# Dense MLPs with weights stationary from the second chunk on: middle values come out already transposed

## The chip, the cores and the metric

The kernel runs on one core of one Trainium2 chip. The metric is the device time of one execution in microseconds (us), as the median of the timed runs. TensorE multiplies matrices, ScalarE and VectorE work elementwise, SyncE issues the weight loads from HBM, GpSimd issues some small ones.

## The reference

Two transformer blocks in sequence on 256 tokens of width 1024, all in float32. Each block has two layers. The first block's two layers each mix by three attentions and end in a dense MLP with a squared ReLU; the second block has retention and a dense SwiGLU MLP, then sparse attention and a mixture of eight experts. The change touches the three dense MLPs only:

```python
# first block, layers 0 and 1: w_ff1 is 1024 x 4096, w_ff2 is 4096 x 1024
ff = jnp.square(jax.nn.relu(hdn @ w_ff1[l])) @ w_ff2[l]
# second block, layer 0: ffn_w_in is 1024 x 2*2816, ffn_w_out is 2816 x 1024
f = swiglu(x, ffn_w_in[l // 2], ffn_w_out[l // 2])    # silu(gate) * up, times ffn_w_out
```

## The kernel before, in words

**Weights as a stream of units.** All large weights come in units of 128 partitions x 1024 floats (512 KB). SyncE loads a unit into one of four `raw` slots. ScalarE rounds it to the faster matmul format (`whi`, line 1391), VectorE subtracts the rounded value from the original (`wlo`, line 1984), and TensorE multiplies with both. ScalarE and VectorE split three units ahead of TensorE (`LEAD`), in rings of four slots. The tokens are split in the same way (`xh`, `xl`), so each product has three terms: token high and token low with the high weights (line 467), token high with the low weights (line 473).

**Operand roles before.** In `unit`, a 128x128 block of the tokens (transposed: 128 model columns x 128 tokens) is the stationary operand, which TensorE loads ahead of each matmul, and the weights move past it, 512 columns at a time (256 for the SwiGLU first products). The result has tokens on the partitions. A unit of 512-column products is 12 matmuls (2 token tiles x 2 blocks x 3 terms); a SwiGLU first-product unit is 24 matmuls of 256 columns.

**The MLP loop.** The middle width is cut into chunks: 8 chunks of 512 for the squared ReLU (`RELU2`), 11 chunks of 256 for SwiGLU (256 gate and 256 up columns). A step, in `step` of the TensorE program, makes the first products of chunk s+1 (4 units, `step_in`, two parts of two units) and the second products of chunk s (`step_out`, 4 units for RELU2, 2 for SwiGLU). The second products need the middle values with the middle width on the partitions, so between the two parts of `step_in` TensorE transposes chunk s (`turn_hidden`, line 566: 8 transposes for RELU2, 4 for SwiGLU), ScalarE copies the result out rounded (line 1452), and VectorE makes the remainder (line 2074). The middle values themselves are made while the second products run: ScalarE activates the sums from PSUM banks 0 and 1 (`activate`, line 1632), VectorE multiplies (`make_hidden`, line 2258). The first chunk's first products are done tile by tile in `mlp`, from banks 4 and 5, and the second products gather in banks 2 to 5. After the last step the last chunk is transposed, and `last_out` does its second products one token tile at a time (lines 487 and 492), so that what follows can begin on tile 0.

**What sets the order.** Every engine runs its own written program; semaphores tie them together. `unit_used` frees a weight slot, `split_hi` and `split_lo` announce a split unit, `evac_act` and `evac_dve` announce that a chunk's PSUM banks were read, `t_ready`, `t_hi` and `t_lo` pass a transposed block through TensorE, ScalarE and VectorE. In the first block's MLPs, VectorE also sums modulation vectors for later layers between its splits, and TensorE adds them over the partitions (line 600). The SwiGLU loop is a hardware loop with two chunks in its body; the RELU2 steps are written out.

Of the kernel before, what the change touches and what calls it, by code (L numbers as in the profile page):

```python
# [20 lines left out]
F32 = mybir.dt.float32  # L21
# [3 lines left out]
ALU = mybir.AluOpType  # L25
ACT = mybir.ActivationFunctionType
AX = mybir.AxisListType.X

P = 128
S = 256  # L30
# [3 lines left out]
RING = 4  # L34
LEAD = 3
EXPERT_RING = 12
UROWS = 2
UCOLS = 512
USIZE = UROWS * UCOLS
# [21 lines left out]
RELU2, SWIGLU, EXPERT = (512, 4, 1, 2), (256, 4, 2, 2), (512, 8, 1, 1)  # L61
# [195 lines left out]
def program(nc, a, consts, decays, out):  # L257
    ctx = ExitStack()
    with ctx:
# [3 lines left out]
        def sem(name):  # L263
            return ctx.enter_context(nc.semaphore(name))
# [3 lines left out]
        whi = sb("whi", [P, RING, USIZE], F32R)  # L268
# [54 lines left out]
        t_ready = sem("t_ready")  # L323
        t_hi = sem("t_hi")
        t_lo = sem("t_lo")
        job_ready = sem("job_ready")
        job_act = sem("job_act")
        job_dve = sem("job_dve")
# [54 lines left out]
        k_cat = work[:, :, 0:768]  # L383
        act_tmp = att[:, 0:1024].rearrange("p (t n) -> p t n", t=NT)
        hidden = att[:, 1024:2048].rearrange("p (t n) -> p t n", t=NT)
        xth = yh[:, :, :].rearrange("p k s -> p (k s)").rearrange("p (t n) -> p t n", t=NT)
        xtl = yl[:, :, :].rearrange("p k s -> p (k s)").rearrange("p (t n) -> p t n", t=NT)
        cos_mla, sin_mla = rope_tab[:, :, 0:16], rope_tab[:, :, 16:32]
# [55 lines left out]
        def pe_program(pe, c):  # L444
# [126 lines left out]
            def turned(e):  # L571
                e.wait_ge(t_lo, c.at("t", 2))
# [267 lines left out]
            def own_attention(e):  # L840
# [4 lines left out]
                for i in range(NSA_STEPS + 2):  # L845
# [12 lines left out]
                    if i == 2:  # L858
                        cmp_turns(e)
                        cmp_outputs(e)  # L860

            def step_in(e, lhs, kind, part, pieces={}):

                wide, _, _, tiles = kind
                if kind is SWIGLU:
                    for i in range(2):
                        unit(e, lhs, tiles, 4 * i, (0, 1), wide, i == 0, i == 1, 4, part * wide)
                elif kind is EXPERT:
                    for i in range(4):  # L870
                        unit(e, lhs, tiles, i * UROWS, (part,), UCOLS, i == 0, i == 3)
                        for piece in pieces.get(part * 4 + i, ()):
                            piece(e)
                else:
                    for i in (2 * part, 2 * part + 1):
                        unit(e, lhs, tiles, i * UROWS, (0, 1), UCOLS, i == 0, i == 3)

            def step_out(e, hid, kind, last=False):

                wide, _, _, tiles = kind  # L880
                for kg in range(wide // 256):
                    for n in range(2):
                        unit(e, hid, tiles, kg * UROWS, (2 + n * tiles, 3 + n * tiles), UCOLS, False,
                             last and kg == wide // 256 - 1)

            def turn_hidden(e, kind):
                e.wait_ge(evac_dve, c.at("chunk", 2))
                if kind is RELU2:
                    e.wait_ge(job_dve, c.at("job_d", 1))
                turn(e, lambda t, b: hidden[:, t, b * P:(b + 1) * P], kind[0] // P, kind[3])  # L890
# [5 lines left out]
            def step(e, lhs, hid, kind, pieces={}, last=False, first=False):  # L896

                if first:
                    e.wait_ge(evac_act, c.at("chunk", 1))
                    e.wait_ge(evac_dve, c.at("chunk", 1))  # L900
                else:
                    chunks_read(e)
                step_in(e, lhs, kind, 0, pieces)
                turn_hidden(e, kind)
                step_in(e, lhs, kind, 1, pieces)
                if first:
                    clear_sums(e, kind)
                c.add("chunk")
                turned(e)
                step_out(e, hid, kind, last)  # L910

            def last_out(e, hid, kind):

                n_kg = kind[0] // 256
                by_tile(e, hid, [(kg * UROWS, (2 + 2 * n, 3 + 2 * n), UCOLS, False, kg == n_kg - 1, UROWS, 0)
                                 for n in range(2) for kg in range(n_kg)], tell=True)

            def mlp(e, src, lhs, hid, width, kind):
                wide, _, pair, tiles = kind
                steps = width // wide  # L920
                tile_turns(src, 0)(e)
                e.wait_ge(evac_act, c.at("chunk", 1))
                e.wait_ge(evac_dve, c.at("chunk", 1))
                if kind is SWIGLU:
                    group = [(4 * i, (4, 5), wide, i == 0, i == 1, 4, part * wide) for part in range(2) for i in range(2)]
                else:
                    group = [(i * UROWS, (4, 5), UCOLS, i == 0, i == 3, UROWS, 0) for i in range(4)]
                by_tile(e, lhs, group, from_turns(src, 1 if kind is SWIGLU else 2))
                c.add("chunk")
                step(e, lhs, hid, kind, first=True)  # L930
                if kind is RELU2:
                    for _ in range(steps - 2):
                        step(e, lhs, hid, kind)
                else:
                    def body(e, i):
                        for _ in range(pair):
                            step(e, lhs, hid, kind)
                    for _ in range((steps - 2) % pair):
                        step(e, lhs, hid, kind)
# [440 lines left out]
        def act_program(act, c):  # L1380
# [216 lines left out]
            def own_attention(e):  # L1597
# [26 lines left out]
                    jobs(e, own_prob_turns(plain, i - 1))  # L1624
                c.add("score", NSA_STEPS)

            def activate(e, kind, bank=0):

                wide, tiles = kind[0], kind[3]
                e.wait_ge(unit_used, c.at("unit", RING))  # L1630
                for t in range(tiles):
                    r = e.activation(act_tmp[:, t, 0:wide], ps[:, bank + t, 0:wide], ACT.Relu if kind is RELU2 else ACT.Silu)
                r.then_inc(evac_act, 1)

            def step(e, hi, kind, pieces={}):
                n = kind[1] // 2
                pass_units(e, n, pieces)
                turn(e, hi, kind[0] // P, kind[3])
                pass_units(e, n, pieces, n)
                c.add("chunk")  # L1640
                activate(e, kind)
                pass_units(e, kind[0] // P, pieces, 2 * n)

            def mlp(e, hi, width, kind, end):
                steps, pair = width // kind[0], kind[2]
                pass_units(e, kind[1], {0: [turn_second]})
                c.add("chunk")
                activate(e, kind, 4)

                if kind is RELU2:  # L1650
                    for _ in range(steps - 1):
                        step(e, hi, kind)
                else:
                    def body(e, i):
                        for _ in range(pair):
                            step(e, hi, kind)
                    loop(e, c, (steps - 1) // pair, body)
                    for _ in range((steps - 1) % pair):
                        step(e, hi, kind)
                turn(e, hi, kind[0] // P, kind[3])  # L1660
                end(e)

            def layer(e, l):
# [314 lines left out]
        def dve_program(dve, c):  # L1978
# [271 lines left out]
            def make_hidden(e, kind, bank=0):  # L2250
# [7 lines left out]
                    r = e.tensor_tensor(hidden[:, t, 0:wide], act_tmp[:, t, 0:wide], other, ALU.mult)  # L2258
                r.then_inc(evac_dve, 1)

            def step(e, hid, kind, pieces={}):
                n = kind[1] // 2
                pass_units(e, n, pieces)
                turn(e, hid[0], hid[1], kind[0] // P, kind[3])
                pass_units(e, n, pieces, n)
                c.add("chunk")
                make_hidden(e, kind)
                pass_units(e, kind[0] // P, pieces, 2 * n)

            def mlp(e, hid, width, kind, end):  # L2270
                steps, pair = width // kind[0], kind[2]
                pass_units(e, kind[1], {0: [turn_second]})
                c.add("chunk")
                make_hidden(e, kind, 4)

                if kind is RELU2:
                    for _ in range(steps - 1):
                        step(e, hid, kind)
                else:
                    def body(e, i):  # L2280
                        for _ in range(pair):
                            step(e, hid, kind)
                    loop(e, c, (steps - 1) // pair, body)
                    for _ in range((steps - 1) % pair):
                        step(e, hid, kind)
                turn(e, hid[0], hid[1], kind[0] // P, kind[3])
                end(e)

            def layer(e, l):
# [1243 lines left out]
```

## Time and profile before

| what | value |
|---|---|
| median of three runs | 2761.65 us (2756.85 to 2762.9) |
| profiled execution, span from first to last instruction | 2758.9 us; time outside the span is not recorded |
| TensorE busy | 2644.0 us, 96% (12868 matmuls, as many weight loads) |
| VectorE busy | 2100.1 us, 76% |
| ScalarE busy | 1607.0 us, 58% |
| chain of waits by engine | TensorE 84%, VectorE 8%, ScalarE 3%, DMA 2% |
| chain by line | L467 47%, L473 23%, L566 2% |
| ReLU² MLP loops | from 378 to 541 us and from 897 to 1057 us |
| SwiGLU MLP loop | from 1300 to 1475 us |

PE is TensorE, PEld its weight loads, DVE VectorE, ACT ScalarE, SP SyncE, POOL GpSimd. Matmuls overlap, so the duration of one says little; the chain of waits shows how long each group holds the end back. A line number is that of the source line that issued the instruction, often in a helper that several stages share.

### The profile page before, as it was taken

The numbers are of one execution on the slowest core, as the hardware profiler recorded it, in microseconds if no ns is written. First come the engines' busy times: TensorE is split into PE (matmuls) and PEld (weight loads), VectorE is DVE, ScalarE is ACT, GpSimd is POOL, SyncE is SP. The second block draws the span as 40 slices with busy tenths as digits, with TensorE's granted clock in tenths as the row PEclk, the third lists the DMA queues.
The fourth block names the chain that finished last, engine by engine and source line by source line (L and its number), as shares of the span: only waits on it lengthen the run. The fifth ranks groups of instructions, "written<-read, shape, count | busy, mean of one in ns | idle before, by whom it ended". The sixth has DMA issues, their size and how long they took to land.

```text
span 2758.9 us, 39587 instructions
## 1 busy us (share of the span) xinstructions
PE 2644.0 (96%) x12868; PEld 2143.1 (78%) x12868; DVE 2100.1 (76%) x2489; ACT 1607.0 (58%) x2100; POOL 21.5 (1%) x39
## 2 busy tenths in 40 slices
PE   7999999989998999999999988999999999999997
PEld 5778778777887787878997866788887888888875
DVE  6766677677667656866447765899989899999998
ACT  3556444456554444444444453777777777777776
POOL 0000000000000000000000000000000000000000
PEclk9999999999999999999999997999999999999999
DMA  8655568665554755545555403899999999999995
GB/s 317 221 199 176 168 222 264 206 216 188 190 170 150 238 180 198 181 137 172 183 181 168 157 1 139 301 364 332 362 330 358 338 346 352 330 363 333 364 352 211
DMA packets 190535, 666.00 MB, mean 241 GB/s; under 512 B 22880, under 2 KB 30688, under 8 KB 189776
## 3 DMA queue, kind: packets, MB, share of 16 engines
q1 hardware_dynamic: 186512, 647.66, 67.3%
q0 software_dynamic: 3904, 16.76, 1.9%
q8 instruction: 73, 1.20, 0.2%
q14 instruction: 46, 0.38, 0.0%
HBM read 663.29 MB, written 1.05 MB: 241 GB/s over the span
## 4 chain that ended last, share of the span: by engine, by line
PE 84%; DVE 8%; ACT 3%; DVEq 2%; DMA 2%; issue 1%; SPq 0%; ACTq 0%
PE ps L467 47%; PE ps L473 23%; PE ps L487 2%; DVE wlo L1984 2%; PE ps L566 2%; PE ps L492 1%; PE ps L1271 1%; DMA ada_raw<-in_w_ada 1%; ACT whi L1391 1%; PE ps L665 1%; DVE mod_sum L2008 1%; DMA proj<-in_w_ada 1%; PE ps L600 1%; DVE xl L2067 0%; PE ps L611 0%
## 5 line engine op out<-in xcount | busy, mean ns | idle before, releaser
L1984 DVE TENSOR_TENSOR wlo<-raw,whi 128x1024 fp32r<-128x1024 f32 x698 | 850.0, 1224 | 395.5 <-ACT whi L1391 384.4
L1391 ACT ACTIVATE whi<-raw 128x1024 fp32r<-128x1024 f32 x698 | 735.4, 1060 | 600.5 <-PE ps L473 533.2
L467 PE MATMUL ps<-whi,xh 128*128 128x512 f32 (+3 forms) x1248 | 448.9, 370 | 0.5 <-issue 0.5
L467 PE MATMUL ps<-whi,xl 128*128 128x512 f32 (+3 forms) x1248 | 437.4, 361 | 0.0
L467 PE MATMUL ps<-whi,gathered_hi 128*128 128x512 f32 x896 | 361.9, 404 | 2.6 <-DVE att L2258 1.8
L467 PE MATMUL ps<-whi,gathered_lo 128*128 128x512 f32 x896 | 355.7, 397 | 0.0
L473 PE MATMUL ps<-wlo,xh 128*128 128x512 f32 (+3 forms) x1248 | 292.4, 362 | 0.0
L473 PE MATMUL ps<-wlo,gathered_hi 128*128 128x512 f32 x896 | 282.8, 397 | 0.0
L467 PEld LDWEIGHTS ps<-whi,xh 128*128 128x128 f32 x1248 | 236.3, 189 | 40.5 <-issue 4.0
L467 PEld LDWEIGHTS ps<-whi,xl 128*128 128x128 f32 x1248 | 236.6, 190 | 35.5 <-issue 1.7
L467 PE MATMUL ps<-whi,yh 128*128 128x512 f32 (+2 forms) x592 | 237.7, 404 | 9.2 <-ACT proj L1431 5.3
L473 PEld LDWEIGHTS ps<-wlo,xh 128*128 128x128 f32 x1248 | 214.6, 190 | 37.7
L467 PE MATMUL ps<-whi,yl 128*128 128x512 f32 (+2 forms) x592 | 228.5, 389 | 0.0
L1984 DVE TENSOR_TENSOR wlo<-spare,whi 128x1024 fp32r<-128x1024 f32 x168 | 204.7, 1225 | 19.0 <-ACT whi L1391 17.6
L1984 DVE TENSOR_TENSOR wlo<-mod_b,whi 128x1024 fp32r<-128x1024 f32 x168 | 205.5, 1223 | 17.4 <-ACT whi L1391 12.4
L1391 ACT ACTIVATE whi<-spare 128x1024 fp32r<-128x1024 f32 x168 | 179.0, 1065 | 52.1 <-PE ps L473 52.1
L1391 ACT ACTIVATE whi<-mod_b 128x1024 fp32r<-128x1024 f32 x168 | 178.4, 1062 | 51.0 <-PE ps L473 50.6
L467 PEld LDWEIGHTS ps<-whi,gathered_hi 128*128 128x128 f32 x896 | 169.5, 189 | 40.5 <-issue 3.3
L473 PEld LDWEIGHTS ps<-wlo,gathered_hi 128*128 128x128 f32 x896 | 168.9, 189 | 41.0
L467 PEld LDWEIGHTS ps<-whi,gathered_lo 128*128 128x128 f32 x896 | 169.6, 189 | 37.2
L467 PE MATMUL ps<-whi,hidden_hi 128*128 128x512 f32 x448 | 178.5, 398 | 2.2 <-DVE hidden_lo L2074 1.3
L467 PE MATMUL ps<-whi,hidden_lo 128*128 128x512 f32 x448 | 177.1, 395 | 0.0
(424 smaller groups left out, 3556.2 us busy)
## 6 DMA issues: line engine op xcount, KB each, us to landing
raw<-in_moe_w_in SPq DMA_DIRECT2D x227, 512.0 KB, 5.0
spare<-in_moe_w_in SPq DMA_DIRECT2D x165, 512.0 KB, 5.4
mod_b<-in_moe_w_out SPq DMA_DIRECT2D x165, 512.0 KB, 5.3
raw<-in_w_ff SPq DMA_DIRECT2D x128, 512.0 KB, 4.3
raw<-in_w_in SPq DMA_DIRECT2D x96, 512.0 KB, 4.4
work<-in_moe_w_in SPq DMA_DIRECT2D x56, 512.0 KB, 5.2
work<-in_moe_w_out SPq DMA_DIRECT2D x56, 512.0 KB, 4.9
ada_raw<-in_w_ada SPq DMA_DIRECT2D x48, 512.0 KB, 4.5
```

The lines of the kernel that those rows point to most:

```text
L467: e.matmul(ps[0:lhs[2], banks[t], at:at + width], part[:, k0 + j, t * P:t * P + lhs[2]], whi[:, slot, w], start=first and j == 0 and part ...
L473: mm = e.matmul(ps[0:lhs[2], banks[t], at:at + width], lhs[0][:, k0 + j, t * P:t * P + lhs[2]], wlo[:, slot, w], start=False, stop=last an ...
L487: e.matmul(ps[:, bank, at:at + width], part[:, k0 + j, t * P:(t + 1) * P], whi[:, slot, w], start=first and j == 0 and part is lhs[0], sto ...
L492: mm = e.matmul(ps[:, bank, at:at + width], lhs[0][:, k0 + j, t * P:(t + 1) * P], wlo[:, slot, w], start=False, stop=last and j == blocks - 1)
L566: tr = e.transpose(ps[:, bank, (j * tiles + t) * P:(j * tiles + t + 1) * P], src(t, b + j), ident)
L600: e.matmul(ps[:, 7, :], k_("ones"), mod_sum[:, n % 2, :], start=True, stop=True).then_inc(mod_summed, 1)
L665: mm = e.matmul(ps[:, 4 + t, h * HD:(h + 1) * HD], side_pT[g][:, at:at + P], v(b, h), start=b == 0, stop=b == t)
L1271: mm = e.matmul(ps[:, bank, j * P:(j + 1) * P], part[:, t, k * P:(k + 1) * P], onehot[b][:, t, :], start=t == 0, stop=t == 1)
L1391: e.activation(whi[:, slot, :], src, ACT.Copy).then_inc(split_hi, 1)
L1984: e.tensor_tensor(wlo[:, slot, :], src, whi[:, slot, :].bitcast(F32), ALU.subtract).then_inc(split_lo, 1)
L2008: last = e.scalar_tensor_tensor(total, w[:, j, :], c_col[:, k:k + 1], total, ALU.mult, ALU.add)
```

## The change

From the second chunk of each dense MLP on, the first products swap the operand roles: a 128x128 block of the weights is stationary and all 256 tokens move (`column_unit`). The sums then come out with the middle width on the partitions, 128 middle columns x 256 tokens, two such blocks side by side in a PSUM bank. ScalarE and VectorE activate and multiply them as before (for SwiGLU now as one 128x512 instruction each), and what they make in `hidden_columns` is rounded by ScalarE straight into the tile that the second products read (`hidden_rounded`), with VectorE's remainder behind it (`hidden_remainder`). The transposes of these chunks are gone. As values are now rounded while the chunk before may still be read, the tile has two halves that take turns (`half`). New semaphores `part_hi` and `part_lo` announce the two parts; TensorE waits for `part_lo` (`parts_made`) where it waited for the transposes. The first chunk keeps the old form. The experts keep the old form throughout.

```diff
+            def column_unit(e, lhs, k0, region, first, last, blocks):
+                slot, _ = c.slot()
+                width = USIZE // blocks
+                e.wait_ge(split_hi, c.at("unit", 1))
+                for m in range(width // P):
+                    out_ = ps[:, (region + m) // 2, (region + m) % 2 * S:(region + m) % 2 * S + S]
+                    for j in range(blocks):
+                        w = slice(j * width + m * P, j * width + m * P + P)
+                        for part in lhs[:2]:
+                            e.matmul(out_, whi[:, slot, w], part[:, k0 + j, :],
+                                     start=first and j == 0 and m % 2 == 0 and part is lhs[0], stop=False)
+                e.wait_ge(split_lo, c.at("unit", RING + 1))
+                for m in range(width // P):
+                    ...
+                        mm = e.matmul(out_, wlo[:, slot, w], lhs[0][:, k0 + j, :], start=False,
+                                      stop=last and m % 2 == 1 and j == blocks - 1)
+                mm.then_inc(unit_used, 1)
+                ...
+            def columns_in(e, lhs, kind, part):
+                for i in range(2):
+                    if kind is SWIGLU:
+                        column_unit(e, lhs, 4 * i, 2 * part, i == 0, i == 1, 4)
+                    else:
+                        column_unit(e, lhs, 4 * part + 2 * i, 0, part == 0 and i == 0, part == 1 and i == 1, UROWS)
...
+            def parts_made(e):
+                c.add("part")
+                e.wait_ge(part_lo, c.at("part"))
...
                 step_in(e, lhs, kind, 0, pieces)
-                turn_hidden(e, kind)
+                if first or kind is EXPERT:
+                    turn_hidden(e, kind)
                 step_in(e, lhs, kind, 1, pieces)
                 if first:
                     clear_sums(e, kind)
                 c.add("chunk")
-                turned(e)
-                step_out(e, hid, kind, last)
+                if first or kind is EXPERT:
+                    turned(e)
+                else:
+                    parts_made(e)
+                step_out(e, hid, kind, last, half)
...
-                turn_hidden(e, kind)
-                turned(e)
-                last_out(e, hid, kind)
+                parts_made(e)
+                last_out(e, hid, kind, (steps - 1) % 2)
...
+            def activate_columns(e, kind):
+                if kind is RELU2:
+                    activate(e, kind)
+                    return
+                e.wait_ge(unit_used, c.at("unit", RING))
+                e.activation(act_tmp[:, 0, :], ps[:, 0, :], ACT.Silu).then_inc(evac_act, 1)
+            def hidden_rounded(e, hi, kind, half):
+                n = kind[0] // P
+                e.wait_ge(evac_dve, c.at("chunk", 2))
+                e.activation(hi[:, half * n:half * n + n, :], hidden_columns[:, 0:n, :], ACT.Copy).then_inc(part_hi, 1)
+            def column_step(e, hi, kind, half, first=False):
+                n = kind[1] // 2
+                pass_units(e, n)
+                if first:
+                    turn(e, hi, kind[0] // P, kind[3])
+                pass_units(e, n)
+                c.add("chunk")
+                activate_columns(e, kind)
+                pass_units(e, 1)
+                hidden_rounded(e, hi, kind, half)
+                pass_units(e, kind[0] // P - 1)
...
+            def hidden_remainder(e, hid, kind, half):
+                n = kind[0] // P
+                w = slice(half * n, half * n + n)
+                c.add("part")
+                e.wait_ge(part_hi, c.at("part"))
+                e.tensor_tensor(hid[1][:, w, :], hidden_columns[:, 0:n, :], hid[0][:, w, :].bitcast(F32),
+                                ALU.subtract).then_inc(part_lo, 1)
```

VectorE's `column_step` has the same order as ScalarE's, with `make_hidden_columns` and `hidden_remainder` in the two places. The hardware loops of ScalarE and VectorE run four times where they ran five, with one more step written out ahead of each.

## Rows read from the trace of the kernel before

**Rows 1.** The page, parts 1 and 2: TensorE's busy time, its granted clock by slice.
```profile
PE 2644.0 (96%) x12868; PEld 2143.1 (78%) x12868; DVE 2100.1 (76%) x2489; ACT 1607.0 (58%) x2100; POOL 21.5 (1%) x39
...
PEclk9999999999999999999999997999999999999999
```

**Rows 2.** Busy time by stretch (length, engines, clock, DMA), one ReLU², one SwiGLU step.
```profile
402.00:426.10 24.10, 24.10 (x109) 19.35 (x108) 18.44 (x22) 10.43 (x12) 0.00 (x0) 1.00 0.79 262
...
1318.60:1336.00 17.40, 17.40 (x126) 16.30 (x126) 8.80 (x9) 7.39 (x9) 0.00 (x0) 1.00 0.55 179
```

**Rows 3.** Chain of waits (start, us held, what), one ReLU² step to the next.
```profile
401.98 0.87 PE ps L566 x8
402.86 1.86 PE ps L467 x8
404.72 0.92 PE ps L473 x4
...
411.23 0.86 PE ps L600 x2
...
426.04 0.87 PE ps L566 x8
```

**Rows 4.** Chain of waits, one SwiGLU step to the next.
```profile
1324.30 0.44 PE ps L566 x4
1324.73 1.89 PE ps L467 x16
1326.62 0.95 PE ps L473 x8
...
1341.71 0.44 PE ps L566 x4
```

**Rows 5.** Timeline of TensorE (start, us, instruction), the last two router products.
```profile
1697.36 0.28 PE L1241 MATMUL ps<-xh,router_lo 128*8 128x256 f32 x1
1697.47 0.28 PE L1241 MATMUL ps<-xl,router_hi 128*8 128x256 f32 x1
```

**Rows 6.** Groups by line, SwiGLU loop (busy us, mean ns, idle before): weight loads.
```profile
L467 PEld LDWEIGHTS ps<-whi,xl 128*128 128x128 f32 x288 | 54.3, 188 | 0.4
```

**Rows 7.** Groups by line, ReLU² loop: split, activation and product.
```profile
L1984 DVE TENSOR_TENSOR wlo<-raw,whi 128x1024 fp32r<-128x1024 f32 x46 | 56.3, 1225 | 30.3 <-ACT whi L1391 29.2
L1391 ACT ACTIVATE whi<-raw 128x1024 fp32r<-128x1024 f32 x46 | 48.8, 1061 | 55.5 <-PE ps L473 55.5
...
L2258 DVE TENSOR_TENSOR att<-att 128x512 f32<-128x512 f32 x12 | 7.7, 686 | 1.5 <-ACT att L1632 1.5
...
L1632 ACT ACTIVATE att<-ps 128x512 f32<-128x512 f32 x12 | 6.5, 596 | 10.0 <-PE ps L473 10.0
```

**Rows 8.** Chain of waits, end of the first ReLU² MLP and of SwiGLU.
```profile
540.63 0.45 PE ps L566 x4
541.11 0.61 ACT yh L1452
541.74 1.30 DVE yl L2074 x2
543.08 1.19 PE ps L487 x4
...
1475.38 0.45 PE ps L566 x4
...
1477.23 1.19 PE ps L487 x4
```

**Rows 9.** Timeline of VectorE, end of SwiGLU: split, then eviction ([idle before it]).
```profile
1477.42 1.23 DVE L1984 TENSOR_TENSOR wlo<-raw,whi 128x1024 fp32r<-128x1024 f32 x1 [0.25 <-ACT whi L1391]
1479.04 0.69 DVE L2549 SCALAR_TENSOR_TENSOR x<-x,ps 128x512 f32<-128x512 f32 x1 [0.39 <-PE ps L492]
```

**Rows 10.** Busy time by stretch: after the first ReLU² MLP, after SwiGLU.
```profile
564.00:570.00 6.00, 5.89 (x22) 5.72 (x23) 2.57 (x4) 1.19 (x2) 0.00 (x0) 0.50 0.44 123
...
1488.00:1493.00 5.00, 4.21 (x12) 3.38 (x13) 4.52 (x9) 1.15 (x2) 0.00 (x0) 0.61 0.34 105
```

More of the change, by code:

```diff
@@ L325, in program @@
         t_lo = sem("t_lo")
+        part_hi = sem("part_hi")
+        part_lo = sem("part_lo")
         job_ready = sem("job_ready")
@@ L385, in program @@
         hidden = att[:, 1024:2048].rearrange("p (t n) -> p t n", t=NT)
+        hidden_columns = att[:, 1024:2048].rearrange("p (b s) -> p b s", b=4)
         xth = yh[:, :, :].rearrange("p k s -> p (k s)").rearrange("p (t n) -> p t n", t=NT)
@@ L860, in own_attention @@
                         cmp_outputs(e)
+            def column_unit(e, lhs, k0, region, first, last, blocks):
[11 more added lines that the diff above has]
+                for m in range(width // P):
+                    out_ = ps[:, (region + m) // 2, (region + m) % 2 * S:(region + m) % 2 * S + S]
+                    for j in range(blocks):
+                        w = slice(j * width + m * P, j * width + m * P + P)
+                        mm = e.matmul(out_, wlo[:, slot, w], lhs[0][:, k0 + j, :], start=False,
+                                      stop=last and m % 2 == 1 and j == blocks - 1)
+                mm.then_inc(unit_used, 1)
+                c.add("unit")
+                for piece in c.passed():
+                    piece(e)
+            def columns_in(e, lhs, kind, part):
[4 more added lines that the diff above has]
+                        column_unit(e, lhs, 4 * part + 2 * i, 0, part == 0 and i == 0, part == 1 and i == 1, UROWS)
             def step_in(e, lhs, kind, part, pieces={}):
                 wide, _, _, tiles = kind
[L866 to L869, printed above, removed]
+                if kind is EXPERT:
                     for i in range(4):
@@ L874, in step_in, with step_out @@
                 else:
-                    for i in (2 * part, 2 * part + 1):
-                        unit(e, lhs, tiles, i * UROWS, (0, 1), UCOLS, i == 0, i == 3)
-            def step_out(e, hid, kind, last=False):
+                    columns_in(e, lhs, kind, part)
+            def step_out(e, hid, kind, last=False, half=0):
                 wide, _, _, tiles = kind
@@ L882, in step_out @@
                     for n in range(2):
-                        unit(e, hid, tiles, kg * UROWS, (2 + n * tiles, 3 + n * tiles), UCOLS, False,
+                        unit(e, hid, tiles, half * wide // P + kg * UROWS, (2 + n * tiles, 3 + n * tiles), UCOLS, False,
                              last and kg == wide // 256 - 1)
@@ L894, in clear_sums, with step @@
                     e.matmul(ps[:, 2 + b, :], zero[0:1, 0:P], zero[0:1, :], start=True, stop=stop)
-            def step(e, lhs, hid, kind, pieces={}, last=False, first=False):
+            def parts_made(e):
+                c.add("part")
+                e.wait_ge(part_lo, c.at("part"))
+            def step(e, lhs, hid, kind, pieces={}, last=False, first=False, half=0):
                 if first:
@@ L908, in step, with last_out @@
                 c.add("chunk")
-                turned(e)
-                step_out(e, hid, kind, last)
-            def last_out(e, hid, kind):
+                if first or kind is EXPERT:
[3 more added lines that the diff above has]
+                step_out(e, hid, kind, last, half)
+            def last_out(e, hid, kind, half):
                 n_kg = kind[0] // 256
-                by_tile(e, hid, [(kg * UROWS, (2 + 2 * n, 3 + 2 * n), UCOLS, False, kg == n_kg - 1, UROWS, 0)
+                by_tile(e, hid, [(half * kind[0] // P + kg * UROWS, (2 + 2 * n, 3 + 2 * n), UCOLS, False, kg == n_kg - 1, UROWS, 0)
                                  for n in range(2) for kg in range(n_kg)], tell=True)
@@ L931, in mlp @@
                 if kind is RELU2:
-                    for _ in range(steps - 2):
-                        step(e, lhs, hid, kind)
+                    for s in range(1, steps - 1):
+                        step(e, lhs, hid, kind, half=s % 2)
                 else:
                     def body(e, i):
[L936 to L939, printed above, removed]
+                        for half in range(pair):
+                            step(e, lhs, hid, kind, half=half)
+                    step(e, lhs, hid, kind, half=1)
                     loop(e, c, (steps - 2) // pair, body)
-                turn_hidden(e, kind)
-                turned(e)
-                last_out(e, hid, kind)
+                parts_made(e)
+                last_out(e, hid, kind, (steps - 1) % 2)
             def layer(e, l):
@@ L1648, in mlp @@
                 activate(e, kind, 4)
+                column_step(e, hi, kind, 1, first=True)
                 if kind is RELU2:
-                    for _ in range(steps - 1):
-                        step(e, hi, kind)
+                    for s in range(2, steps):
+                        column_step(e, hi, kind, s % 2)
                 else:
                     def body(e, i):
[L1655 to L1660, printed above, removed]
+                        for half in (1, 0):
+                            column_step(e, hi, kind, half)
+                    column_step(e, hi, kind, 0)
+                    loop(e, c, (steps - 3) // pair, body)
                 end(e)
@@ L2259, in make_hidden, with make_hidden_columns, column_step @@
                 r.then_inc(evac_dve, 1)
+            def make_hidden_columns(e, kind):
+                if kind is RELU2:
+                    make_hidden(e, kind)
+                    return
+                e.wait_ge(evac_act, c.at("chunk", 2))
+                e.tensor_tensor(hidden[:, 0, :], act_tmp[:, 0, :], ps[:, 1, :], ALU.mult).then_inc(evac_dve, 1)
+            def hidden_remainder(e, hid, kind, half):
[5 more added lines that the diff above has]
+                                ALU.subtract).then_inc(part_lo, 1)
+            def column_step(e, hid, kind, half, first=False):
+                n = kind[1] // 2
+                pass_units(e, n)
+                if first:
+                    turn(e, hid[0], hid[1], kind[0] // P, kind[3])
+                pass_units(e, n)
+                c.add("chunk")
+                make_hidden_columns(e, kind)
+                pass_units(e, 1)
+                hidden_remainder(e, hid, kind, half)
+                pass_units(e, kind[0] // P - 1)
             def step(e, hid, kind, pieces={}):
@@ L2274, in mlp @@
                 make_hidden(e, kind, 4)
+                column_step(e, hid, kind, 1, first=True)
                 if kind is RELU2:
-                    for _ in range(steps - 1):
-                        step(e, hid, kind)
+                    for s in range(2, steps):
+                        column_step(e, hid, kind, s % 2)
                 else:
                     def body(e, i):
[L2281 to L2286, printed above, removed]
+                        for half in (1, 0):
+                            column_step(e, hid, kind, half)
+                    column_step(e, hid, kind, 0)
+                    loop(e, c, (steps - 3) // pair, body)
                 end(e)
```

## The prediction

> **What bounds the kernel now.** I read the page first: TensorE is busy 96% of the span and its clock line stands at 9 or more in all slices but one [rows 1]. A busy TensorE need not be a full one, so the next view was the busy time by stretch, for one ReLU² step and one SwiGLU step [rows 2]: there TensorE is busy for all of it at granted clock 1.00, VectorE for 18.44 of 24.10 us and 8.80 of 17.40, ScalarE for less. The waits of TensorE inside the MLP loops came back empty. So in the dense MLPs only what TensorE issues counts, and the chain of waits says how long each piece holds the chain [rows 3, 4].
>
> The reader should see two things in those rows. First, the matmuls overlap (one lasts some 400 ns), so the price is the pace: eight 512-column matmuls hold the chain 1.86 us, 232 ns each; sixteen of 256 columns hold it 1.89 us, 118 ns each. Second, the transposes of the middle values (L566) stand in the chain by themselves: 0.87 us for the eight of a ReLU² step, 0.44 us for the four of a SwiGLU step.
>
> **The change, part by part.**
>
> *Transposes inside the steps.* A ReLU² MLP has 8 chunks. The transposes of chunk 0 stay, those of the last stand after the loop (below), six groups go: 6 x 0.87 = 5.22 us per MLP. The first of the six and the next are [rows 3]; the second ReLU² MLP repeats them. SwiGLU has 11 chunks: nine groups go, 9 x 0.44 = 3.96 us; the first two of the nine are in [rows 4]. What is late next is the following weight unit's first matmul, which already waits for nothing, so the gain is whole.
>
> *First products with other operand roles.* For SwiGLU the count stays at 24 matmuls of 256 columns per unit, only the roles of weight block and token block are swapped. I price that at nothing. A ReLU² unit goes from 12 matmuls of 512 columns to 24 of 256, with twice the weight loads. A unit of the old form takes (426.04 - 401.98 - 0.87 - 0.86) / 8 = 2.79 us, the 0.86 being the modulation sum [rows 3]; a unit of the 256-column form takes 1.89 + 0.95, about 2.845 us over the SwiGLU step [rows 4]. Seven chunks of four units: 28 x 0.055 = +1.54 us per MLP. No row shows weights as the stationary operand. Bound below: 256 columns at half of 232 ns, 116 ns, no cost; the router product, which has the same token tiles moving and only an 8-column block to load, stands at 0.12 us between starts [rows 5], so at the full clock the moving columns alone already make the pace. Bound above: weight loads that can't overlap at all, 188 ns each [rows 6]; nearer, a load share of 16.30 us for 126 loads, 129 ns a load [rows 2]. I take 118.5 ns, the SwiGLU pace, because it has the same count, sizes and type, and its loads are hidden: transposes, which load 128 columns each too, follow each other at 0.87 / 8 = 109 ns [rows 3], below 118.5.
>
> The Trainium skill (TensorE: Matmul & The Clock Gate, Back-to-back issue gap) gives each matmul a fixed 2.5 ns on top of its columns; an estimate from it is 24 x 109.2 ns against 12 x 215.8 ns, +0.03 us per unit, and the whole sum would be -19.4 us. The trace has a dearer pace at both sizes (118 and 232 ns), so the rows are used.
>
> *ScalarE and VectorE.* Gone are the PSUM copies and subtractions of the transposed values; added is one rounding copy and one remainder per chunk, SBUF to SBUF. Prices by width: 1.06 us and 1.23 us for 128x1024 (as the splits L1391 and L1984), 0.60 and 0.69 us for 128x512 (as L1632 and L2258) [rows 7]. Both engines do about the same work per step as before, and TensorE hides it: three units are split ahead, 8.4 us. The new wait is that VectorE's remainder waits for ScalarE's copy; behind it are queued VectorE's splits, for which TensorE waits. The chain from the end of a step's first products, even if nothing overlapped, is activation 2 x 0.60, product 2 x 0.69, split 1.06, rounding 1.06, split 1.23, remainder 1.23: 7.2 us for ReLU². Its values are wanted 8 units (22 us) later, at the end of the MLP 4 units (11.2 us) later. For SwiGLU it is 0.60 + 0.69 + 1.06 + 0.60 + 1.23 + 0.69 = 4.9 us against 6 units, and against 2 units (5.6 us) at the end. So the cost is nothing; without that cover it would be up to the difference.
>
> *The ends of the MLPs.* Now the last chunk is transposed with nothing beside it: TensorE starts the transposes at 540.63 and the last products at 543.08, 2.45 us, and the first four of these take 1.19 us where four take 0.92 [rows 8, 3]: 2.72 us. After the change the values are ready by then. VectorE is idle before it evicts the first result at this end, so nothing else is late: -2.72 us, twice (the second end looks the same). For SwiGLU: 1.85 + 0.27 = 2.12 us on TensorE [rows 8]. But there VectorE's weight split ends at 1478.65 and only 0.39 us of idle time stands between it and the eviction [rows 9]. The split must follow ScalarE's copy, which can start when the last unit is done (1475.38); with 1.06 and 1.23 us the split ends near 1477.75, and the eviction starts at 1477.8 in place of 1479.04. I take -1.24 us; the other bound is -2.12.
>
> *Nothing else moves:* no DMA is added or removed, the load queue waits on the splits and these keep their order, the loop bodies keep two chunks.
>
> Sum: ReLU² 2 x (-5.22 + 1.54 - 2.72) = -12.8; SwiGLU -3.96 - 1.24 = -5.2; together **-18.0 us**, 0.65%. It is made against the profiled execution, whose span is 2758.9 us; what lies around its span isn't shown, and the median of the runs, 2761.65, lies 2.75 above it. I subtract from the median: **2743.7 us**.
>
> **The rivals.**
>
> *A. Weight loads become the bound (slower).* The loads double in the ReLU² products, and blocks that were just written by ScalarE and VectorE are now loaded. 96 units, 2304 matmuls, are affected. If the pace goes from 118.5 to the 129 ns of [rows 2], a unit is 3.1 us: 56 x 0.315 + 40 x 0.26 = 28 us on top of -21.1 us (the sum without its +3.1): +7 us, 2769 us. It decides from 118.5 + 18.0 / 2304 = 126.3 ns on. For it: the load share of 94% in the SwiGLU step against 80% in the ReLU² step [rows 2]. Against it: the 109 ns of the transposes, and that this 94% costs the SwiGLU step nothing that can be seen beside the router's 0.12 us. The Trainium skill (Perfetto Trace Analysis, Identifying the Most-Contended Engine) judges TensorE by the share of its weight loads, and by that rule the change goes the wrong way; no run here shows it yet. 8%.
>
> *B. TensorE waits for the middle values (no change).* If the remainder or the splits behind it come late, TensorE waits at the start of each second product. A wait of 0.87 us (ReLU²) and 0.44 us (SwiGLU) per step takes all the loop gain back and leaves the ends less the added columns, -3.6 us: 2758 us. Against it: 7.2 us of work against 22 us. 7%.
>
> *C. The clock after the MLPs (faster still).* After two of the three ends the granted clock falls to its lower level, 1.2 GHz, once TensorE had stood idle between short bursts: 0.50 over 6 us and 0.61 over 5 us [rows 10]. With less idle time ahead of them both stretches may go: 3.0 + 1.95 us, 2738.7 us. They may as well stay, as the gaps right before them are VectorE's, or come up at the third end too (+3 us, 2746.7). 13% for both gone.
>
> **How the numbers follow.** The forecast has 72%. The three runs of before lie within 6 us of each other, so I call everything within 0.2% (5.5 us) the same. Faster: the forecast and C, 85%; same: B, 7%; slower: A, 8%. The range from 2735 to 2754 holds the forecast with the bounds of the SwiGLU end (0.9 us), of the 256-column pace (116 ns takes 3 us off; 122 ns adds 8 us), C and the spread of runs; outside it are A and B, and a little of the tails.
>
> **What would show it.** In the profile after: no L566 groups in the chain inside the loops but one per MLP; step-in units at 2.84 to 2.85 us in both kinds; ReLU² steps of about 23.4 us with a modulation sum and SwiGLU steps of 17.0; the last products starting right behind the last unit; no TensorE wait on the new remainder line. Units of 2.9 us or longer would show A, idle time of TensorE ahead of the second products B. Wrong in kind would be a time over 2756.

## The result, and the profile after

The changed kernel takes **2756.47 us** (median of 12 runs, 2752.02 to 2762.48) where the kernel before takes 2761.45 us (median of 12 runs beside them, 2756.85 to 2765.62). The ratio is 0.998 with a 95% interval of 0.9973 to 0.9988: faster, but by 5.0 us and not by the 18.0 us forecast. That is within the 0.2% (5.5 us) that the prediction calls the same, to which it gave 7%. The time lies outside the predicted range of 2735 to 2754. The profiled execution took 2757.7 us, its span 2755.9 us.

The page of the kernel after, first its totals and then its part 3, the DMA queues (packets, MB, share of time):

```profile
span 2755.9 us, 40527 instructions
PE 2641.5 (96%) x13388; PEld 2167.9 (79%) x13388; DVE 2096.7 (76%) x2465; ACT 1606.4 (58%) x2076; POOL 21.5 (1%) x39
...
q14 instruction: 57, 0.47, 0.1%
```

Against [rows 1] TensorE has 520 matmuls more and is busy 2.5 us less. The last line is one I did not read before predicting: queue 14 carries instructions. The page of the kernel before has this:

```profile
q14 instruction: 46, 0.38, 0.0%
```

Eleven packets of 8192 bytes more, of 190,550: they turn out to mark the largest loss.

**Inside the MLPs.** The chain of waits of the kernel after, one ReLU² step to the next (start, us held, what), to set against [rows 3]:

```profile
397.68 1.91 PE ps L875 x16
399.59 0.96 PE ps L882 x8
400.56 1.92 PE ps L875 x16
402.47 0.96 PE ps L882 x8
...
411.99 0.86 PE ps L603 x2
...
420.28 0.94 PE ps L476 x4
421.22 1.92 PE ps L875 x16
```

No transpose (now L569) stands in it. The step takes 421.22 - 397.68 = 23.54 us where it took 24.06. A column unit (L875, L882) holds the chain 1.92 + 0.96 = 2.88 us, not the 2.845 forecast. The first two units of this MLP and the first step of SwiGLU have the forecast pace; nearly all other column units don't:

```profile
373.05 1.89 PE ps L875 x16
374.94 0.95 PE ps L882 x8
```

One SwiGLU step to the next, for [rows 4]:

```profile
1310.05 1.92 PE ps L875 x16
1311.97 0.96 PE ps L882 x8
...
1327.15 1.92 PE ps L875 x16
```

17.10 us where it took 17.41. The busy time of these two stretches (length, PE, PEld, DVE, ACT, POOL, granted clock, DMA share, GB/s), for [rows 2]:

```profile
397.70:421.20 23.50, 23.50 (x148) 20.89 (x148) 18.21 (x21) 10.41 (x11) 0.00 (x0) 1.00 0.82 271
...
1310.10:1327.10 17.00, 17.00 (x121) 15.94 (x120) 8.64 (x8) 7.36 (x8) 0.00 (x0) 1.00 0.53 182
```

TensorE is busy for all of both, at granted clock 1.00, and the waits of TensorE inside the MLP loops are empty, as before.

**The ends.** The chain at the end of the first ReLU² MLP, for [rows 8]:

```profile
538.09 0.93 PE ps L476 x4
539.02 0.93 PE ps L490 x4
...
544.66 0.69 DVE work L2578
```

The last products (L490) start the moment the last unit is done, and four of them take 0.93 us, not 1.19. From the end of the last unit to the eviction L2578 it is 544.66 - 539.02 = 5.64 us. In the kernel before, the same stretch runs from 540.63 to this eviction, 8.33 us:

```profile
548.96 0.69 DVE work L2486
```

The timeline of VectorE at the end of SwiGLU (start, us, instruction, idle before it in brackets), for [rows 9]:

```profile
1465.14 1.22 DVE L2047 TENSOR_TENSOR wlo<-raw,whi 128x1024 fp32r<-128x1024 f32 x1 [1.62 <-ACT whi L1428]
1466.28 0.68 DVE L2641 SCALAR_TENSOR_TENSOR x<-x,ps 128x512 f32<-128x512 f32 x1
```

The eviction now follows the split with no idle time, 2.32 us after the last unit's end at 1463.96; before it was 1479.04 - 1475.38 = 3.66 us.

**Where the gain went.** The weight splits are 1146 in both kernels, so the k-th split of ScalarE can be set against the k-th, by time from the start of the span, in the two profiled executions. The difference (after less before) reads +1.0 us at 368 us, -4.3 at 552, -2.8 at 887, -8.3 at 1067, -8.6 at 1296, -12.8 at 1483, -14.3 at 1573, -9.7 at 1659, -9.2 at 1985, -6.3 at 1991, -3.0 at 2254 and at the end. So from 368 to 1573 us, where all that the change touches is done, the kernel had gained 15.3 us, of which the three MLPs by themselves gave 5.3, 5.5 and 4.2 us (splits at 368 and 556, 887 and 1075, 1290 and 1486 us). It lost 5 us in the sparse attention and 6.2 us at two places in the expert stage, neither of which the change edits.

The first loss is the clock: the sparse attention, kernel after and then kernel before, in the columns of the busy time by stretch given above.

```profile
1633.00:1653.00 20.00, 15.59 (x63) 13.92 (x64) 8.46 (x15) 4.02 (x7) 0.00 (x0) 0.50 0.02 6
```
```profile
1643.00:1663.00 20.00, 14.03 (x93) 12.26 (x90) 11.77 (x21) 6.24 (x15) 0.00 (x0) 0.83 0.05 13
```

After, the granted clock stood at its lower level, 1.2 GHz, for all of the 20 us. Before, the same matmuls begin 14 us later, at 1647.4, and the mean clock of the stretch around them was 0.83; they took 15.3 us there and 19.9 after, which is nearly all of this loss. Where the clock falls in this stage differs from execution to execution: in the one of e1 (below), which has the same TensorE program as the kernel after, it was 0.89 over 1630 to 1660 us, and these matmuls took 15.3 us again.

The second loss is a stall. The experts are a hardware loop with two experts in its body. It runs three passes, so it returns twice; the last two experts are written out behind it. At its first return the chain of the kernel after has this:

```profile
1979.91 0.04 ACT whi L1428
...
1980.31 4.27 issue
...
1984.72 0.15 ACT out_hi L1946
```

"Issue" is time in which nothing that the profile records as work or wait stands in the way. ScalarE's timeline there, kernel after and then kernel before:

```profile
1984.72 1.08 ACT L1946 ACTIVATE out_hi<-ps 128x512 fp32r<-128x512 f32 x2 [3.75 <-PE ps L476]
```
```profile
1990.47 1.09 ACT L1883 ACTIVATE out_hi<-ps 128x512 fp32r<-128x512 f32 x2 [0.33 <-PE ps L473]
```

The same instruction, 3.75 us of idle time ahead of it against 0.33. The releaser named, the matmul, is only the last semaphore event; it says when the instruction could have started, not what held it. Behind it TensorE runs dry:

```profile
1986.80 0.50 PE L470 MATMUL ps<-whi,gathered_hi 128*128 128x512 f32 x1 [1.33 <-ACT whi L1428]
```

The difference moves by +2.9 us at this return and by +3.3 us at the second, where the same row of ScalarE has 4.12 us of idle time ahead of it. TensorE's own idle time is the larger part of that: in the 23.0 us from 1978 us it issues 89 matmuls and is idle for 2.1 us; before, the same 89 took 20.1 us with no idle time. In the same stretch queue 14 fetches 8192 bytes at 1982.2, 1982.7, 1987.2 and 1994.5 us, four times more around the second return (2239.5 to 2251.9) and once in the middle of each pass that follows a return: ten packets. In the kernel before it fetches nothing from 1881 to 2504 us.

### The profile page after: what moved, and what is told of

It is laid out like the page before. It is cut to its first block, busy times and chain, and to the rows that moved or that the text cites. A ratio compares the mean times of both kernels' runs of the same rounds, so it can differ in the third digit from the quotient of the medians.

```text
span 2755.9 us, 40527 instructions
## 1 busy us (share of the span) xinstructions
PE 2641.5 (96%) x13388; PEld 2167.9 (79%) x13388; DVE 2096.7 (76%) x2465; ACT 1606.4 (58%) x2076; POOL 21.5 (1%) x39
## 2 busy tenths in 40 slices
DMA packets 190550, 666.15 MB, mean 242 GB/s; under 512 B 22880, under 2 KB 30688, under 8 KB 189776
## 4 chain that ended last, share of the span: by engine, by line
PE 84%; DVE 7%; ACT 3%; DVEq 2%; DMA 2%; issue 2%; SPq 0%; ACTq 0%
PE ps L470 40%; PE ps L476 20%; PE ps L875 7%; PE ps L882 3%; PE ps L490 2%; DVE wlo L2047 2%; PE ps L569 1%; PE ps L495 1%; DMA ada_raw<-in_w_ada 1%; PE ps L1308 1%; ACT whi L1428 1%; PE ps L668 1%; DVE mod_sum L2071 1%; DMA proj<-in_w_ada 1%; PE ps L780 1%
## 5 line engine op out<-in xcount | busy, mean ns | idle before, releaser
L470 PE MATMUL ps<-whi,xh 128*128 128x512 f32 (+2 forms) x704 | 280.4, 399 | 1.9 <-ACT proj L1468 1.7
L470 PE MATMUL ps<-whi,xl 128*128 128x512 f32 (+2 forms) x704 | 270.8, 386 | 0.0
L875 PE MATMUL ps<-xh,whi 128*128 128x256 f32 x768 | 188.5, 284 | 0.0
L875 PE MATMUL ps<-xl,whi 128*128 128x256 f32 x768 | 188.1, 283 | 0.0
L476 PE MATMUL ps<-wlo,xh 128*128 128x512 f32 (+2 forms) x704 | 186.8, 388 | 0.0
L470 PEld LDWEIGHTS ps<-whi,xh 128*128 128x128 f32 x704 | 133.2, 189 | 32.5 <-issue 3.4
```

The costliest lines, as they stand in the source:

```text
L470: e.matmul(ps[0:lhs[2], banks[t], at:at + width], part[:, k0 + j, t * P:t * P + lhs[2]], whi[:, slot, w], start=first and j == 0 and part ...
L476: mm = e.matmul(ps[0:lhs[2], banks[t], at:at + width], lhs[0][:, k0 + j, t * P:t * P + lhs[2]], wlo[:, slot, w], start=False, stop=last an ...
L875: e.matmul(out_, whi[:, slot, w], part[:, k0 + j, :], start=first and j == 0 and m % 2 == 0 and part is lhs[0], stop=False)
```

## The experiments

Theory L (theory I in the expectations): the place of the expert loop in an engine's program costs some 6 us, and without that the change gains some 12 us. Rival M (rival II there): the stall is a consequence of the MLPs' new timing or of other memory traffic, and moves with the code of the change. An empty `drain` is the padding; it does no work, and stands where the engine is idle anyway.

```
def padding(e, n):
    for _ in range(n):
        e.drain()
```

**e1: the changed kernel, ScalarE's loop back at 30 past a block** (116 drains in its ReLU² steps, the loop begins at 1822):

```diff
 column_step(e, hi, kind, 1, first=True)
+if kind is RELU2:
+    padding(e, 4)
...
     column_step(e, hi, kind, s % 2)
+    padding(e, 9)             # behind each of the six others
```

> The changed kernel with 116 empty drains added to ScalarE's program, spread over the ReLU2 steps, so that its expert loop starts at the same place within a 128-instruction (8 KB) block as in the kernel before (instruction 1821 in place of 1693, both 29 past a block's start; the changed kernel's starts at 1705, 41 past one). Theory I (placement): the 12 instructions that the change adds to ScalarE push the body of the expert loop over one more block, and it is fetched anew in each turn; here the two stalls at the loop's returns (3.0 and 3.3 us in the trace of the changed kernel) and the instruction fetches inside the loop are gone, and the time is 6 us below the changed kernel's, about 2750 us. Rival II (the stall comes from when the loop is entered, or from the weight loads around it): the stalls stay, about 2756 us.

Measured: **2749.59 us** (2746.62 to 2751.59; before 2761.67), ratio 0.9952 (0.9939 to 0.9966). 116 instructions more, 6.9 us less than the change alone. The three MLPs gain the same 5.3, 5.5 and 4.2 us, and at the two returns nothing is lost. Queue 14 has 47 packets, and ScalarE's row at the return:

```profile
1980.08 1.09 ACT L1954 ACTIVATE out_hi<-ps 128x512 fp32r<-128x512 f32 x2 [0.34 <-PE ps L476]
```

**e2: the kernel before, ScalarE's loop moved to 42 past a block** by 12 drains, with nothing else of the change:

```diff
 step(e, hi, kind)
+if 0 < s:                     # behind six of the seven ReLU² steps
+    padding(e, 1)
```

> The kernel before with 12 empty drains added to ScalarE's program, so that its expert loop starts where the changed kernel's does (instruction 1705). Nothing else of the change is in it. Theory I (placement): both returns of the expert loop stall and the time is 6 us above the kernel before, about 2767 us. Rival II: the same time as before, 2761 us.

Measured: **2769.92 us** (2767.32 to 2774.09), ratio 1.0029 (1.0017 to 1.0042): 8.2 us slower from twelve empty instructions. Queue 14 has 57 packets, as after, and the row is

```profile
1992.89 1.08 ACT L1890 ACTIVATE out_hi<-ps 128x512 fp32r<-128x512 f32 x2 [4.87 <-PE ps L473]
```

Set split against split, e2 falls behind the kernel before by 4.2 us at each of the two returns; up to the first return it stays within 2.2 us of it. The stall comes without the change and goes with the change in place. M falls: the two runs move the stall by padding alone, in both directions.

That e2 pays more than the change (8.2 against 6.9 us) may be the clock: in its profiled execution the granted clock stands at its lower level for 3.4 us right behind each return (from 1994.7 and 2254.1 us), in that of the kernel after behind neither.

**e3 and e4: one kind at a time**, the other kind on its old steps, ScalarE's loop placed at 30 past a block by 14 and 102 drains.

```diff
+COLUMNS = (RELU2,)            # e3; (SWIGLU,) in e4
...
-                if first or kind is EXPERT:
+                if first or kind not in COLUMNS:
                     turn_hidden(e, kind)
```

> The column form in the two ReLU2 MLPs alone, SwiGLU as before, with ScalarE's expert loop at the place of the kernel before (14 empty drains). By the sum corrected with the measured pace (28 units at 2.88 in place of 2.79 us): 2 x (-5.2 - 2.7 + 2.5) = -10.8 us, 2751 us. If the ends of the MLPs give nothing (the clock takes it back): -5.4 us, 2756 us.

> The column form in the SwiGLU MLP alone, ReLU2 as before, with ScalarE's expert loop at the place of the kernel before (102 empty drains). By the sum corrected with the measured pace (40 units at 2.88 in place of 2.845 us): -4.0 - 1.2 + 1.4 = -3.8 us, 2757.5 us. If nothing of the end is won: -2.6 us, 2759 us.

Measured: e3 **2750.42 us**, ratio 0.9956 (0.9942 to 0.9969), as expected. e4 **2764.58 us**, ratio 1.0009 (1.0000 to 1.0018), 7 us over what was expected. In e4 queue 14 again has 57 packets, and this time it is VectorE whose row at the return shows the hole:

```profile
1990.46 1.29 DVE L3176 TENSOR_TENSOR out_lo<-ps,out_hi 128x512 fp32r<-128x512 f32 x2 [3.85 <-issue]
```

I had placed ScalarE only. With the ReLU² steps left in the old form VectorE's program is 14 instructions longer (2878), and its loop begins 16 past a block where it had begun 2 past.

**e5: e4 with VectorE's loop back at 2 past a block** (114 drains):

```diff
+padding(e, 1)
 for _ in range(steps - 1):
     step(e, hid, kind)        # VectorE's ReLU² steps
+    padding(e, 8)
```

> The column form in SwiGLU alone again, now with 114 empty drains in VectorE's program too, so that both ScalarE's and VectorE's expert loops start at the place of the kernel before (30 and 2 instructions past a block's start). In the first try VectorE's loop had moved from 2 to 16 past a block's start. Theory I, widened: the block count matters on every engine whose program is fetched through that queue, and VectorE's move of 14 cost the 6 us there; now no stall at the loop's returns, -3.8 us against the kernel before, 2758 us. Rival II: the SwiGLU column form itself costs time, 2764 us as in the first try.

Measured: **2755.72 us**, ratio 0.9978 (0.9969 to 0.9987): 8.9 us less than e4, and 6.6 below the kernel before. Queue 14 has 48 packets. That is 2.3 us below what was expected, and 1.2 us of it is the pace of SwiGLU's units, which are back at 2.85 us here (see e6).

**e7: the kernel before, VectorE's loop moved to 16 past a block** by 14 drains, one behind each ReLU² step:

```diff
 step(e, hid, kind)            # VectorE's ReLU² steps
+padding(e, 1)
```

> The kernel before with 14 empty drains in VectorE's program, which move its expert loop from 2 to 16 instructions past a block's start, and nothing of the change. Theory I, widened: the returns of the loop stall, +6 us, about 2768 us. Rival II: 2761.7 us.

Measured: **2771.5 us**, ratio 1.0033 (1.0021 to 1.0045), 9.2 us slower. Queue 14 has 56 packets. Split against split, 3.8 us are lost at the first return and 6.1 at the second, behind which the granted clock stands at its lower level for 6.8 us. VectorE's row at the first:

```profile
1995.78 1.29 DVE L3033 TENSOR_TENSOR out_lo<-ps,out_hi 128x512 fp32r<-128x512 f32 x2 [4.31 <-issue]
```

**e6: e1 with the matmuls of a column unit in another order**, for the pace of 120 ns. In the change the token's high and low part follow each other on one weight block, so that the same block is loaded twice in a row. Theory P: that repeated load costs the 1.3 ns by which 120.0 lies above 118.7. Here a different block is loaded each time:

```diff
-for j in range(blocks):
-    w = slice(j * width + m * P, j * width + m * P + P)
-    for part in lhs[:2]:
+for part in lhs[:2]:
+    for j in range(blocks):
+        w = slice(j * width + m * P, j * width + m * P + P)
```

> The changed kernel with ScalarE's loop at the place of before, and in the column units the loop over the token parts (high, low) put outside the loop over the weight blocks: the same matmuls, but no two in a row load the same weight block. Theory P: the pace of 120.0 ns in place of 118.7 comes from loading the same block twice in a row; the units take 2.845 us, and the time is 3 us below the kernel that has only the place restored (2749.6), about 2746.5 us. Rival: the pace comes from the swapped roles themselves; units stay at 2.88 us, 2749.6 us.

Measured: **2746.21 us** (2744.05 to 2749.25), ratio 0.9946 (0.9932 to 0.9959). The time is the one that theory P gives, but its reason isn't there. The chain of e6 in a ReLU² step and in a SwiGLU step:

```profile
404.95 1.92 PE ps L875 x16
406.87 0.96 PE ps L882 x8
...
1313.87 1.90 PE ps L875 x16
1315.77 0.95 PE ps L882 x8
```

ReLU² units stay at 2.88 us; only SwiGLU's go to 2.85. And e5, which keeps the order of the change, has that SwiGLU pace too:

```profile
1318.99 1.90 PE ps L876 x16
1320.89 0.95 PE ps L883 x8
```

Theory P falls. Of the 4.2 us between the profiled executions of e6 and e1, 1.2 come in SwiGLU, 1.1 just ahead of it and some 1.7 behind it, up to 1555 us; in the last two the granted clock stands at its lower level longer in e1, by 3.4 and 6.8 us. Of the two medians' 3.4 us, no more than that 1.2 can be the order's, and e5 has that pace without it.

## Why the prediction was wrong

**The step that failed: "Nothing else moves".** I asked whether DMAs, queues and loops move in what they do, and not whether they move in the program. Twelve instructions more on ScalarE put the unchanged expert loop across a limit, and two returns of it cost 6.9 us (after less e1, medians); e2 and e7 give 8.2 and 9.2 us for the same step in the kernel before. The row that would have raised it, the instruction queue in part 3 of the page, was at hand, but its count for the changed program was not: the sum ought to have had this as a rival, at nothing or some microseconds. Without these 6.9 us the time would have lain inside the range, as e1's does.

**The term that was mis-sized: the pace.** Column units take 2.88 us in nearly all steps, 120.0 ns a matmul; I took 118.5. That is 96 x 0.035 = +3.4 us, of which 40 x 0.035 = 1.4 us fall on the SwiGLU units that I priced at nothing. It lies within the bounds given, 116 to 129 ns, and well below the 126.3 ns from which rival A would decide. The estimate from the Trainium skill (TensorE: Matmul & The Clock Gate, Back-to-back issue gap), 109.2 ns, lies further from the rows than the pace I took. The formula behind it is stated there for an isolated matmul, which the prediction leaves out; these stand in a stream.

**What held.** The transposes inside the steps are gone whole: a ReLU² step is 24.06 - 23.54 = 0.52 us shorter, and 0.87 less four units' 0.09 (2.88 against 2.79) is 0.51; a SwiGLU step is 0.31 us shorter, and 0.44 less four times 0.035 is 0.30. The ends: 8.33 - 5.64 = 2.69 us at the first, 2.69 at the second (5.63 against 8.32), forecast 2.72; at SwiGLU's end 3.66 - 2.32 = 1.34 us, forecast 1.24. ScalarE's and VectorE's new work cost TensorE nothing: no wait inside the loops.

**The sum again**, in medians: -18.0 + 3.4 (pace) + 6.9 (loop place) = -7.7 us, against -5.0 measured. The cause of the 2.7 us left is not shown. The clock may be it: the mean granted clock was 0.9779 over the 12 runs after, 0.9788 over e1's and 0.9807 over the 16 runs of before beside e1. A straight line through clock and time has 1.9 us per 0.001 within those 16 and 0.9 within the 16 beside e5, e6 and e7, so an estimate for 0.0028 is 2.5 to 5.3 us. What lowers the clock in after and e1 is open: e6 changes both kinds too and has 0.9798, against 0.9801 of before beside it.

e3 and e5 alone gain 11.2 and 6.6 us, 17.8 together. That this is close to the forecast is luck, as the forecast has the cheaper pace; and e1, which has both, gains 12.1. Inside the MLPs the parts do add up: by the splits e3 gains 10.8 us there, e5 5.4 and e1 15.0, and the 1.2 us between are SwiGLU's pace, 118.7 ns in e5 and 120.0 in e1. By these executions the rest of the difference lies in stages that none of them edits. It may be the clock, but this was not tried.

**The rivals.** A, weight loads as the bound: no; the share of weight loads rose from 80% to 89% in the ReLU² step and stayed at 94% in SwiGLU's, and both steps got shorter. By the measure of the Trainium skill that was cited for A (Perfetto Trace Analysis, Identifying the Most-Contended Engine) the larger share leaves less headroom; here the step got shorter with it, as the 20.89 us of loads lie beside 23.50 us of matmuls without an idle time of TensorE. B, TensorE waiting for the middle values: no; the time of B (2758 us) is nearly the one measured, but the mechanism is absent, which only the trace tells. C, a better clock after the MLPs: no; both stretches stayed. In the kernel after:

```profile
557.80:564.60 6.80, 4.79 (x18) 4.62 (x19) 4.36 (x5) 1.19 (x2) 0.00 (x0) 0.50 0.64 208
...
1472.60:1479.40 6.80, 5.27 (x16) 4.25 (x17) 6.33 (x10) 2.26 (x4) 0.00 (x0) 0.50 0.23 77
```

The mark "wrong in kind over 2756" was met by half a microsecond, less than the runs differ among themselves, so that it was met is chance. That something outside the steps had been left out is shown by e1 and e2, not by the mark.

**A version that beats both:** e1 and e6, 12.1 and 16.1 us under the medians of before beside them; most of what e6 has over e1 is not traced to its order.

## What to carry to other kernels

An edit that changes the number of instructions ahead of a hardware loop moves that loop in the program of its engine; compare the instruction queue's packets of both pages, and where they rise, look at the first instruction behind each return for idle time whose releaser had long been done. When a change gives less than its sum, set the k-th of a repeated instruction against the k-th of the other trace: the steps in that difference say where the loss is, and here half of it lay 500 us behind the last edited line. And a time that agrees with a theory (e6 with P, the result with B) proves nothing until the row that the theory speaks of has changed.

## What was not expected of the hardware

**Loop returns.** A loop of 278 (ScalarE) or 305 (VectorE) instructions returned without a fetch or with 3.75 to 5.54 us of idle time (the least in the kernel after, the most in e4), depending on where it lay by 12 or 14 instructions; the two returns together cost 6.9 to 9.2 us.

**Two paces.** 256-column matmuls ran at one of two steady paces, 118.7 or 120.0 ns apart, over nearly whole MLPs. In SwiGLU column units it was 120.0 in after, e1 and e4, and 118.7 in e5 and e6; e4 and e5 have the same TensorE program. Neither the operand roles nor the order of the loads decides it; what does stays open.
